# Second up-projection of an fp32 decoder step: all of its weight blocks as plain fp32 products

## What was changed

`PLAIN_UP` goes from 4 to 16, so all 16 blocks of each `up1` chunk are plain: one fp32 matmul per block, the unsplit chunk against `xg`, the scaled x in fp32, 140 columns. The splitting of those 22 chunks falls away on ScalarE and VectorE (`split_hi` and `split_lo` return at once for chunks with 16 plain blocks), and so does the splitting of x for this stage (`norm_hi` keeps `xg` only, `norm_lo` is not called). The second half of a tile's bank, which held the products of `xl`, is no longer written; its copy into `a_low` (ScalarE) and the addition to the first half (VectorE) go, and VectorE scales straight from PSUM. The layout of the stream, the order of the blocks and the buffers of the chunks stay.

```diff
-EXTRA, PLAIN_UP = 2, 4
+EXTRA, PLAIN_UP = 2, 16
@@ buffers
-                a_low = sb("a_low", [128, 2, 2, M], stack=s)
@@ norm_hi
-            act.activation(xh[:, m, cols(n)], x[:, m, cols(n)], ACT.Identity, scale=gains[:, n, m:m + 1]).then_inc(h_hi, 1)
+            if n < 3:
+                act.activation(xh[:, m, cols(n)], x[:, m, cols(n)], ACT.Identity, scale=gains[:, n, m:m + 1]).then_inc(h_hi, 1)
             if n >= 2:
                 act.activation(xg[:, m, :], x[:, m, Q0:N], ACT.Identity, scale=gains[:, n, m:m + 1]).then_inc(h_full, 1)
@@ TensorE
             def second_x(k):
-                pe.wait_ge(h_lo, 3 * KD + k + 1)
                 pe.wait_ge(h_full, KD + k + 1)
@@ ScalarE, ffn
-                        if L == 1:
-                            act.wait_ge(products, TILE_END[p, 2 * s + 1])
-                            if s >= 2:
-                                act.wait_ge(taken, n0 + 2 * s - 2)
-                            act.activation(a_low[:, s % 2], pair_low(n0 + 2 * s), ACT.Copy).then_inc(low_out, 1)
                         split_hi(act, CHUNK0[p] + s + SPLIT)
                         taps0(s)
@@ VectorE, ffn, take
                     src, dst = pair(n0 + 2 * j, w), a_ring[:, j % ARING]
-                    if L == 1:
-                        src = a_low[:, j % 2]
-                        dve.wait_ge(low_out, j + 1)
-                        dve.tensor_tensor(src, src, pair(n0 + 2 * j, w), add).then_inc(low_added, 1)
-                        dve.wait_ge(low_added, j + 1)
@@ VectorE, between wo and up1
                 add_tile(dve, "wo", m)
                 if m == 0:
                     split_lo(dve, SPLIT1 + 1)
-                else:
-                    norm_lo(dve, 3, m - 1)
-            norm_lo(dve, 3, KD - 1)
             split_lo(dve, SPLIT1 + 2)
             ffn(1)
```

## The program it belongs to

```python
D_MODEL, D_FF, CONV_W = 1024, 2816, 3

def conv_ffn(h, past, norm_g, w_up, conv_w, conv_b, w_down):
    length = h.shape[1]
    a = rms_norm(h, norm_g) @ w_up
    a_ext = jnp.concatenate([past.astype(a.dtype), a], axis=1)
    c = conv_b + sum(conv_w[j] * a_ext[:, j:j + length] for j in range(CONV_W))
    gate, val = jnp.split(c, 2, axis=-1)
    y = (jax.nn.silu(gate) * val) @ w_down
    return y, a_ext[:, -(CONV_W - 1):]
```

## Baseline

| what | before |
|---|---|
| device time, median of 2 runs | 592.18 us (591.88 to 592.49) |
| profiled execution: its own time | 592.6 us |
| profiled execution: span of the slowest core | 590.8 us (cores 586.9 to 590.8) |
| TensorE matmul busy | 566.6 us, 96% |
| VectorE busy | 416.1 us, 70% |
| ScalarE busy | 283.1 us, 48% |
| GpSimd busy | 178.5 us, 30% |
| DMA moved | 113.46 MB, mean 192 GB/s |
| chain of waits, TensorE's share | 85% |

### Profiler output for the unedited kernel

The page is one execution under the profiler, slowest core; times in us unless marked ns, Lnnn a source line. Parts: engine busy times, 40 slices in busy tenths (PEclk is TensorE's granted clock), DMA queues, the critical chain, the costliest instruction groups (busy, mean ns, idle before and its releaser), DMA issues.

```text
span 590.8 us, 10582 instructions; the slowest of 8 cores (586.9 to 590.8 us)
## 1 busy us (share of the span) xinstructions
PE 566.6 (96%) x4298; PEld 544.1 (92%) x4298; DVE 416.1 (70%) x688; ACT 283.1 (48%) x419; POOL 178.5 (30%) x194
## 2 busy tenths in 40 slices
PE   0999998999999999999999999999889999999998
PEld 0888898999999999999999999999768999999998
DVE  2645459999675699898989665535746699999310
ACT  4654452444545665656556445421544766564100
POOL 3800009775043114343433022221311333323100
PEclk9999999999999999999999999999879999999999
DMA  8986334654455255454545454565404787777770
GB/s 247 273 305 223 143 144 107 179 179 148 156 202 202 99 213 200 153 205 153 206 148 209 164 194 160 197 214 166 158 2 160 273 288 268 252 263 275 268 272 17
DMA packets 20593, 113.46 MB, mean 192 GB/s; under 512 B 2712, under 2 KB 6680, under 8 KB 7608
## 3 DMA queue, kind: packets, MB, share of 16 engines
q1 hardware_dynamic: 20544, 112.78, 55.3%
HBM read 111.40 MB, written 1.61 MB: 191 GB/s over the span
## 4 chain that ended last, share of the span: by engine, by line
PE 85%; DVE 9%; issue 3%; DMA 1%; ACT 1%; POOL 0%; SPq 0%; DVEq 0%; POOLq 0%; ACTq 0%
PE ps L655 17%; PE ps L646 16%; PE ps L649 14%; PE ps L650 14%; PE ps L599 11%; PE ps L652 8%; DVE wl L356 3%; DVE u L1085 2%; DVE v L1064 2%; DMA raw<-stream 1%; DVE u L1070 1%; ACT wh L348 1%; PE ps L760 1%; PE ps L791 1%; PE ps L675 1%
## 5 line engine op out<-in xcount | busy, mean ns | idle before, releaser
L356 DVE TENSOR_TENSOR wl<-raw,wh 128x2048 fp32r<-128x2048 f32 (+1 forms) x71 | 160.2, 2256 | 70.0 <-ACT wh L348 70.0
L655 PE MATMUL ps<-xs,wl 128*128 128x268 f32 (+1 forms) x776 | 206.4, 266 | 0.0
L348 ACT ACTIVATE wh<-raw 128x2048 fp32r<-128x2048 f32 (+1 forms) x71 | 130.6, 1840 | 112.6 <-PE ps L655 84.5
L649 PE MATMUL ps<-xs,wh 128*128 128x268 f32 x512 | 147.7, 288 | 0.0
L655 PEld LDWEIGHTS ps<-xs,wl 128*128 128x128 f32 x776 | 146.8, 189 | 0.0
L650 PE MATMUL ps<-xs,wh 128*128 128x268 f32 x512 | 146.5, 286 | 0.0
L650 PEld LDWEIGHTS ps<-xs,wh 128*128 128x128 f32 x512 | 96.4, 188 | 0.1
L649 PEld LDWEIGHTS ps<-xs,wh 128*128 128x128 f32 x512 | 96.4, 188 | 0.1
L1385 POOL COPY a_ring<-past 128x4 f32<-128x4 f32 x44 | 45.6, 1042 | 73.5 <-DVE fs L1176 73.2
L652 PE MATMUL ps<-xs,wh 128*128 128x280 f32 x264 | 66.8, 342 | 0.0
L1352 POOL TENSOR_TENSOR v<-v,lngb 128x768 f32<-128x768 f32 x16 | 45.1, 2817 | 69.0 <-DVE v L1064 68.3
(11 more groups left out here) (171 smaller groups left out, 1017.6 us busy)
## 6 DMA issues: line engine op xcount, KB each, us to landing
raw<-stream SPq DMA_DIRECT2D x84, 1024.0 KB, 5.8
extra<-stream SPq DMA_DIRECT2D x16, 1024.0 KB, 5.1
lngb<-ln_in SPq DMA_DIRECT2D x8, 256.0 KB, 6.8
x<-x_in SPq DMA_DIRECT2D x2, 536.0 KB, 7.4
bs<-bs_in SPq DMA_DIRECT2D x1, 1072.0 KB, 12.5
wsr<-ws_in SPq DMA_DIRECT2D x1, 560.0 KB, 15.8
y_out<-x SPq DMA_DIRECT2D x8, 70.0 KB, 4.2
table<-table_in SPq DMA_DIRECT2D x1, 516.0 KB, 17.1
```

What stands on the lines that cost most here:

```text
L348: act.activation(wh[:, i % SPLIT, c], chunk_buffer(q)[:, c], ACT.Copy).then_inc(w_hi, 1)
L356: dve.tensor_tensor(wl[:, i % SPLIT, c], chunk_buffer(q)[:, c], wh[:, i % SPLIT, c].bitcast(f32), sub).then_inc(w_lo, 1)
L649: pe.matmul(o, high, hi[:, k, c], start=k == 0, stop=False, skip_group_check=True)
L655: ins = pe.matmul(o, low, hi[:, k, c], start=False, stop=k == K - 1, skip_group_check=True)
```

## A guess before measuring

TensorE was taken as the bound, paced in up1 by VectorE. Up1 was to fall from 87.5 to 84.3 us, with wo and down1 unchanged: a gain of about 3.2 us, giving 589.0 us, 8 times in 10 between 587.4 and 590.6 us.

## Timing with the edit

Change in run time: -0.58%.

The kernel after takes 589.02 us (median of 9 runs) against 592.43 us for the one before (median of 8 runs beside it): 3.41 us less, a ratio of 0.9942 with a 95% interval of 0.9931 to 0.9954. It is faster, clear of the noise, by 0.6%. The medians here count all runs, also the few in the chip's slower state (one of each kernel above, at 641.55 and 658.93 us), while the ratios compare fast runs alone, each kernel with the one before timed beside it.

The account below looks back on a forecast made before the run.

Parts of the forecast that it names:

- VectorE as what paced it: In up1, VectorE, busy 19.83 of 20 us with splitting weights and joining tile halves, was said to pace TensorE.
- without a gap: In up1 and down1 before the change, TensorE's matmuls were said to be busy without a gap at granted clock 1.00.
- a plain block of 140 columns: Up1's new block, priced from down1's 360 plain fp32 records in 42.67 us: 0.239 us, so 3.82 us per chunk of 16.
- The stage, forecast at 84.3 us: Up1 after: 352 blocks at 0.239 us, 84.1 us, plus some 0.2 us for the norm's product; 87.5 us before.
- a gain of about 3.2 us: Up1's forecast saving, 87.5 to 84.3 us; work taken off VectorE and ScalarE was said to be worth no more.
- the plain product no cheaper than the split one: On TensorE in up1, plain products were said to cost no less than split ones, limiting the gain to about 3.2 us.
- Its way to the other side: Up1's weight stream: 275 GB/s needed; at only 253 GB/s, chunks take 4.14 us and the kernel ends at about 596 us.

## Looking back

### Why the prediction was right, and what in it was off

**The main cause.** Before, VectorE set the pace of the second up-projection: per chunk of 16 weight blocks it took 4.02 us (the subtraction that makes the low parts, the join and scaling of the tiles, the convolution; it was busy 19.83 of 20 us), and TensorE's products only 3.83 to 3.84 us. The change takes half of VectorE's work away, and TensorE runs at its own pace. What shows it is the kernel in which TensorE makes only plain products while VectorE and ScalarE go on splitting and joining: 592.76 us, a ratio of 1.0000 (0.9988 to 1.0011) to the kernel before. From the second chunk of the stage to the end of the kernel it runs the same 1024 TensorE records as the changed kernel, in 125.03 us instead of 121.75. Those 3.28 us are nearly the whole gain of 3.41 us. ScalarE is not the cause: with half of the low parts left out on VectorE, and ScalarE working as before, the kernel took 589.94 us, and TensorE no longer waited.

How a wait shows on an engine that seems busy throughout can be read in the trace of the kernel before, around one border of two chunks (start us, length us, engine, line, operation):

```profile
500.59 1.75 DVE L356 TENSOR_TENSOR wl<-extra,wh 128x1536 fp32r<-128x1536 f32 x1
...
501.26 1.01 PEld L646 LDWEIGHTS ps<-xg,extra 128*128 128x128 f32 x8
501.32 1.16 PE L646 MATMUL ps<-xg,extra 128*128 128x140 f32 x8
502.26 0.43 DVE L1140 TENSOR_TENSOR a_low<-a_low,ps 128x280 f32<-128x280 f32 x1
502.39 0.19 PEld L652 LDWEIGHTS ps<-xs,wh 128*128 128x128 f32 x1
502.39 0.40 PE L652 MATMUL ps<-xs,wh 128*128 128x280 f32 x1
```

The weight loads of the plain blocks end at 502.27. The next chunk's first load starts only at 502.39, 0.05 us after VectorE's subtraction ends (500.59 + 1.75 = 502.34). VectorE's next work is the join of the chunk before the one that TensorE has just finished: it is a whole chunk behind, and has used up the lead that the three buffers of split weights gave it. The lead can be read from the same trace: the low parts of the third chunk were ready 3.03 us before TensorE's first load of it (463.83 and 466.86), those of the sixth 0.14 us (478.24 and 478.38), and from the eighth on about 0.05 us (486.27 and 486.32), which is a load that starts as soon as VectorE is done. So the first chunks did not show the wait:

```profile
473.81 1.00 PE ps L646 x8
...
477.65 1.00 PE ps L646 x8
...
481.50 1.00 PE ps L646 x8
...
485.39 1.00 PE ps L646 x8
...
489.42 1.00 PE ps L646 x8
...
493.44 1.00 PE ps L646 x8
```

In this chain of before, chunk after chunk is 3.84, 3.85, 3.89, then 4.03 and 4.02 us apart, and so to the last at 541.69 (4.02 to the 545.71 that follows). That first pace is TensorE's own, with split products; it was in the profile ahead of the change. From 485.39 to 545.71 there are 15 chunks; 15 times the 0.19 us between 4.02 and 3.83 are 2.9 us, most of the gain.

**Step by step.** A length is given below beside the times: from the start of the last row of the chain that has matmuls of `wo`, the stage ahead, to the kernel's last matmul. It was 138.34 us before and 135.00 us after, a gain of 3.34 us.

- The prediction took TensorE as the bound and VectorE as what paced it. The kernel with plain products but VectorE's work kept shows that, and so do two runs that kept TensorE's products and only lightened VectorE: with half of the low parts left out the kernel took 589.94 us, ratio 0.9954 (0.9938 to 0.9971); with the tile halves not joined (ScalarE's copy and VectorE's addition left out) 589.37 us, ratio 0.9949 (0.9934 to 0.9964).
- It read TensorE's matmuls, busy 20.00 of 20 us, as being without a gap before the change. That reading was off: the weight loads of the same stretch were busy 19.38 us, and 20.00 of 20 us in the stage after the change. The matmul column shows 20.00 in both and can't show the wait.
- It priced a plain block of 140 columns from the last down-projection, which was plain already, at 0.239 us. After, the last row of the chain holds 1024 records in 121.75 us. The 352 of the down-projection take 41.7 us of it, if they take the 0.1185 us each of before; the other 672 take 80.0 us, 0.119 us each and 0.238 us per block. The stage, forecast at 84.3 us, ran from 459.4 (450.24, where the last row with matmuls of `wo` starts, and the 9.19 us that this row took before) to 543.5 (463.49 + 80.0): 84.1 us.
- It forecast a gain of about 3.2 us, worth no more because TensorE then has no pause left. 3.41 us were measured on the medians, 3.34 us in the chain. The 47.3 us of VectorE's time and 38.4 us of ScalarE's that went with it brought nothing further. That the forecast of 589.0 us met 589.02 us so closely is luck: it started from 592.18 us, 0.25 us below the later median of the kernel before, and its gain was 0.2 us too small.
- It called the plain product no cheaper than the split one. That was off, by a little: with VectorE lightened but split products kept, the length was 135.44 us in both such runs (135.44 to 135.58 us over all their cores), and 135.00 us with plain products (134.99 to 135.00). So some 0.4 us come from the product itself, seen only once VectorE no longer paces; the ratios are too close to show it, and it rests on the chains alone. A chunk of 12 split and 4 plain blocks took 3.83 us in these two runs; less 4 times 0.238 us, that leaves 0.240 us for a split block. The Trainium skill, page "FP8 and Floating Point Precision", section "TensorE Precision Notes", gives true fp32 as 4 passes through the array; an estimate from that, 4 x 140 columns with each taken as one clock of 2.4 GHz, is 0.233 us. The trace agrees to within 2%, with its 0.238 us at a granted clock of 1.00.
- Its way to the other side was the weight stream, if that held no more than 253 GB/s. It held 276 GB/s over the stage, and TensorE's weight loads were busy 20.00 of 20 us: no wait for weights. The 264 GB/s of before had been what TensorE asked for and not a limit of the stream: with half of the low parts left out the stream moved 273 GB/s from 500 to 520 us, and with the halves not joined 277 GB/s.

**How far the gain follows the amount of plain work.** It doesn't. With 8 of 16 blocks plain the kernel took 589.76 us, ratio 0.9950 (0.9934 to 0.9967), and the length above had 3.04 of the 3.34 us, though only 4 of the 12 split blocks of a chunk had become plain. Once VectorE's work per chunk is under TensorE's, the rest of the relief is idle time on VectorE. Nor can the gain of the relief and that of the product be measured one by one and added: relief alone brought 2.90 us, and the product alone 0.07 us (138.27 us for 138.34), since what TensorE saved it then waited.

### What to carry to other kernels

Where two engines of a stage are both near full, compare the pace of one unit of work (here a chunk) with what each engine needs alone: the gain of lightening the slower one ends where the other takes over, and a small relief may bring nearly all of it. An engine that looks 100% busy can still be waiting: look at its weight loads, at the records per stretch, and at the first units of the stage, which run on a lead and show its own pace. Price the new instruction from a stage of the same kernel that already uses it.

### What had not been expected of the hardware

The same stream kept the DMA engines busy to different degrees. In the same 80 us after the change, both the slowest core (core 4, the first row) and a faster one (core 1, the second) moved 276 GB/s, one at a DMA share of 0.92 and the other at 0.83 (share and GB/s are the last columns):

```profile
463.50:543.50 80.00, 80.00 (x673) 80.00 (x673) 40.45 (x161) 18.65 (x43) 20.89 (x61) 1.00 0.92 276
463.50:543.50 80.00, 80.00 (x674) 80.00 (x673) 42.73 (x176) 19.40 (x45) 21.63 (x63) 1.00 0.83 276
```

The stretch of before with 278 GB/s had 0.80. A third core had 0.90 at 275 GB/s with a span of 583.7 us, among the short ones, so a high share did not go with a long span. In these rows the busy share of the DMA is no measure of what it moves, and 0.92 was not yet a limit, as TensorE's weight loads had no gap beside it; what makes the share differ between cores was not tried.
